# A gate matrix built in two halves of 64 key rows instead of four quarters of 32

**Profiler page.** The page is one execution under the profiler, slowest core; times in us unless marked ns, Lnnn a source line. Parts: engine busy times, 40 slices in busy tenths (PEclk is TensorE's granted clock), DMA queues, the critical chain, the costliest instruction groups (busy, mean ns, idle before and its releaser), DMA issues.

```text
span 2540.0 us, 42518 instructions
## 1 busy us (share of the span) xinstructions
PE 2290.8 (90%) x17474; PEld 1596.0 (63%) x17474; DVE 1772.4 (70%) x3479; ACT 469.8 (18%) x994; POOL 945.6 (37%) x777
## 2 busy tenths in 40 slices
PE   6999978787888879998798799999999999999997
PEld 3555547576666764344588677776776677775664
DVE  2111263265887876776898967898999888875777
ACT  2111233143334311001222110000011000000101
POOL 0000000001455642444410016666655666764653
PEclk9999989788999989999999599999999999999999
DMA  8341120501566764768870059999999999999997
GB/s 322 134 163 65 66 84 2 207 3 60 196 219 200 228 213 154 289 249 300 321 297 27 2 183 347 385 382 407 402 400 352 409 402 395 393 399 411 409 409 304
DMA packets 163932, 646.94 MB, mean 255 GB/s; under 512 B 21063, under 2 KB 21959, under 8 KB 158299
## 3 DMA queue, kind: packets, MB, share of 16 engines
q0 software_dynamic: 110592, 402.70, 42.3%
q1 hardware_dynamic: 53146, 241.52, 24.7%
HBM read 635.50 MB, written 8.65 MB: 254 GB/s over the span
## 4 chain that ended last, share of the span: by engine, by line
PE 60%; DVE 15%; DMA 12%; issue 6%; ACT 4%; POOL 2%; another core or an unknown queue 2%; SPq 0%; DVEq 0%; POOLq 0%; ACTq 0%
DMA arena<-in_peer_v,arena 9%; PE ps L1122 9%; PE ps L1133 8%; PE ps L613 7%; PE ps L1144 5%; PE ps L1098 4%; PE ps L1005 2%; DVE arena L2151 2%; PE ps L1038 2%; PE ps L1063 2%; PE ps L1048 2%; PE ps L617 2%; POOL arena L2331 1%; DMA arena<-in_peer_u,arena 1%
## 5 line engine op out<-in xcount | busy, mean ns | idle before, releaser
L1133 PE MATMUL ps<-arena 128*128 128x512 f32 x1024 | 466.3, 598 | 23.4 <-DVE arena L2190 20.7
L1122 PE MATMUL ps<-arena 128*128 128x256 f32 x2048 | 481.0, 389 | 0.0
L2331 POOL DMA_INDIRECT arena<-in_peer_u,arena x256 | 333.1, 1301 | 355.2 <-DVE arena L1939 189.7
L1122 PEld LDWEIGHTS ps<-arena 128*128 128x128 f32 x2048 | 392.6, 195 | 69.8 <-issue 19.8
L2331 POOL DMA_INDIRECT arena<-in_peer_v,arena x256 | 291.7, 1139 | 214.9 <-DVE arena L2151 148.4
L2319 POOL DMA_INDIRECT arena<-in_peer_u,arena x128 | 172.1, 1344 | 525.1 <-DVE arena L1939 323.9
L2151 DVE SCALAR_TENSOR_TENSOR arena<-arena 128x1024 f32<-128x1024 f32 x252 | 315.1, 1283 | 71.4 <-DMA arena<-in_peer_v,arena 70.0
L1133 PEld LDWEIGHTS ps<-arena 128*128 128x128 f32 x1024 | 194.7, 192 | 222.3 <-issue 212.2
L2146 DVE SCALAR_TENSOR_TENSOR arena<-arena 128x1024 bf16<-128x1024 f32 x256 | 303.0, 1222 | 34.0 <-DMA arena<-in_peer_u,arena 29.0
L1144 PEld LDWEIGHTS ps<-arena 128*128 128x128 bf16 x3072 | 206.2, 157 | 69.5 <-issue 46.4
L1144 PE MATMUL ps<-arena 128*128 128x32 bf16 x3072 | 209.0, 243 | 23.0 <-DVE arena L2183 22.1
(11 more groups left out here) (364 smaller groups left out, 3102.6 us busy)
## 6 DMA issues: line engine op xcount, KB each, us to landing
arena<-in_uT SPq DMA_DIRECT2D x128, 512.0 KB
arena<-in_peer_v SPq DMA_DIRECT2D x128, 512.0 KB
arena<-in_w_ada SPq DMA_DIRECT2D x12, 2048.0 KB, 13.0
arena<-in_peer_wq SPq DMA_DIRECT2D x12, 2048.0 KB, 9.2
arena<-in_w_in SPq DMA_DIRECT2D x6, 2048.0 KB, 8.2
arena<-in_w_out SPq DMA_DIRECT2D x4, 2048.0 KB, 9.5
arena<-in_peer_u,arena POOLq DMA_INDIRECT x384
arena<-in_peer_v,arena POOLq DMA_INDIRECT x384
```

The costliest lines, as they stand in the source:

```text
L1122: m = pe.matmul(ps[:, 4 + i % 2, 0:ND], us[i % UB][:, k, :], hTd[:, k, :], start=(k == 0), stop=(k == KD - 1))
L1133: m = pe.matmul(ps[:, 2 * r + c, :], sgel[:, i % SBUFS, P * r:P * r + P], vs[i % VB][:, 512 * c:512 * c + 512], start=(i == 0), stop=(i == ...
L2331: pool.indirect_dma_start(gring[:, n % RING, :], None, a[("peer_u", "peer_v")[e]][0], bass.IndirectOffsetOnAxis(ap=ids[:, t, m:m + 1], axi ...
```

**Old kernel.**

- measured time: 2508.87 us
- span of the profiled execution: 2540.0 us
- TensorE (PE) busy: 2290.8 us, 90%
- VectorE (DVE) busy: 1772.4 us, 70%
- DMA: 646.94 MB, mean 255 GB/s
- PE, first product L1122: 481.0 us, 2048 matmul records
- PE, second product L1133: 466.3 us, 1024 matmul records
- PE, gate groups L1144: 209.0 us, 3072 matmul records

**Computes.**

```python
q = (x @ p['peer_wq'][l]).reshape(T, PEER_HEADS, 2, PEER_HALF)
s = jnp.einsum('thpd,phkd->thpk', q, p['peer_keys'][l])
sv, si = lax.top_k(s, PEER_TOPK)
...
eidx = jnp.take_along_axis(cidx.reshape(...), pos, axis=-1)   # key row * 128 + key column
gate = jax.nn.softmax(top_s, axis=-1)
...
act = jax.nn.gelu(jnp.einsum('cd,ced->ce', xc, u_tab[ic]), approximate=False) * gc
return jnp.einsum('ce,ced->cd', act, v_tab[ic])
...
x = x + gate2 * peer(h, p, l)
y = rmsnorm(x, final_norm)
```

**Change tried.** The gate matrix is held as one buffer of 64 key rows. The first half is built ahead of the loop, the second half during tiles 1 to 61: its group k is written over the two key rows 2k and 2k+1 that `weigh` has finished with, and the last two groups go into spare room. A group now has 64 columns to a matmul and a copy of 512 elements. The gathered rows are given out evenly over tiles 7 to 126; before, 400 of them came by tile 95 and 112 after it. The buffers of the final norm move to other places, and the residual comes in two transfers.

```diff
-QI = 32
+QI = 64
+SPARE = 2
 GROUPS = ND // GRP
 NPART = NKEY // QI
...
 def rows_by(i):
-    return max(0, min(EARLY, (i - 7) * EARLY // 88)) + max(0, min(ROWS - EARLY, (i - 95) * (ROWS - EARLY) // 31))
+    return max(0, min(ROWS, (i - 7) * ROWS // 119))
 
 
 def groups_by(i):
-    return min(NPART * GROUPS, GROUPS + GROUPS * (i // QI) + min(GROUPS, (i % QI + 1) * 8 // 7))
+    second = (i + 1) // 2 if i < QI - 2 * SPARE else GROUPS - SPARE + i - (QI - 2 * SPARE) + 1
+    return GROUPS + min(GROUPS, second)
...
-        gmat = at(SB - 2 * QI * ND, 2 * QI, ND)
+        gmat = at(SB - QI * ND, QI, ND)
+        late = at(gmat.offset, GROUPS, QI, GRP)
...
-                    sp.dma_start(xr, spill).then_inc(S("ld_xr"), 16)
+                    sp.wait_ge(S("one_mm"), NPART * GROUPS)
+                    sp.dma_start(at(cand.offset, 4, D), spill[:, 0:4, :]).then_inc(S("ld_xr"), 16)
+                    sp.dma_start(xr[4], spill[:, 4, :]).then_inc(S("ld_xr"), 16)
...
-                if q >= 2:
-                    act.wait_ge(S("a_ok"), QI * (q - 1))
-                A(gmat[:, QI * (q % 2):QI * (q % 2) + QI, GRP * k:GRP * k + GRP], ps[:, 6 + g % 2, 0:QI * GRP].rearrange("p (t i) -> p i t", i=QI),
-                  ACT.Copy).then_inc(S("g_ev"), 1)
+                if q == 0:
+                    to = gmat[:, :, GRP * k:GRP * k + GRP]
+                elif k < GROUPS - SPARE:
+                    act.wait_ge(S("a_ok"), 2 * k + 2)
+                    to = late[:, k, :, :]
+                else:
+                    to = spare[:, k - (GROUPS - SPARE), :, :]
+                A(to, ps[:, 6 + g % 2, :].rearrange("p (t i) -> p i t", i=QI), ACT.Copy).then_inc(S("g_ev"), 1)
...
-                V.tensor_tensor(sgel[:, i % SBUFS, :], sgel[:, i % SBUFS, :], gmat[:, i % (2 * QI), :], ALU.mult).then_inc(S("a_ok"), 1)
+                v = sgel[:, i % SBUFS, :]
+                if i < QI:
+                    V.tensor_tensor(v, v, gmat[:, i, :], ALU.mult).then_inc(S("a_ok"), 1)
+                else:
+                    n = (GROUPS - SPARE) * GRP
+                    w = v[:, 0:n].rearrange("p (g c) -> p g c", c=GRP)
+                    V.tensor_tensor(w, w, late[:, 0:GROUPS - SPARE, i - QI, :], ALU.mult)
+                    w = v[:, n:ND].rearrange("p (g c) -> p g c", c=GRP)
+                    V.tensor_tensor(w, w, spare[:, :, i - QI, :], ALU.mult).then_inc(S("a_ok"), 1)
...
-            for d in range(2):
-                split_gates(d)
-                for g in range(d * GROUPS // 2, (d + 1) * GROUPS // 2):
-                    one_hots(g)
-                    if g % 4 == 3:
-                        first_stage(1, g // 2 - 1, g // 2 + 1)
+            split_gates(0)
+            split_gates(1)
+            for g in range(GROUPS):
+                one_hots(g)
+                if g % 4 == 3:
+                    first_stage(1, g // 2 - 1, g // 2 + 1)
```

More of the change, by code:

```diff
@@ L313, in program @@
         edd = tk0(2, 3, SLOTS)
+        spare = at(edd.offset, SPARE, QI, GRP)
+        assert edd.offset + SPARE * QI * GRP <= hv.offset + 3 * DR
         hbias = at(rw.at_ + DR, 2 * DR)[0:1, :]
@@ L324, in program @@
         half = lambda v, *dims: v.bitcast(mybir.dt.bfloat16).rearrange("p (a b c) -> p a b c", a=dims[0], b=dims[1], c=dims[2])
+        junk = hr(D).bitcast(mybir.dt.bfloat16).rearrange("p (a b) -> p a b", b=D)
+        one_j_at = hr.at_
         one_j = half(hr(2 * P * GRP // 2), 2, P, GRP)
-        one_i = [half(hr(3 * QI * GRP // 2), 3, QI, GRP) for _ in range(2)]
-        same_i = half(hr(QI * GRP // 2), 1, QI, GRP)
+        one_i = [half(hr(3 * QI * GRP // 2), 3, QI, GRP), half(at(gates.offset, 3 * QI * GRP // 2), 3, QI, GRP)]
+        assert gates.offset + 3 * QI * GRP // 2 <= gmat.offset
+        same_i = half(tk(QI * GRP // 2), 1, QI, GRP)
         iota8 = half(hr(P * GRP // 2), 1, P, GRP)
         slot5 = half(hr(5 * ND // 2), 5, 2, P)
-        junk = hr(D).bitcast(mybir.dt.bfloat16).rearrange("p (a b) -> p a b", b=D)
         us = [at(x.offset + i * D, KD, P) for i in range(UB)]
         vs = [at(x.offset + (UB + i) * D, D) for i in range(VB)]
-        xr = at(gmat.offset, NT, D)
-        fnorm = at(gmat.offset + NT * D, D)
-        yo = [at(gmat.offset + (NT + 1 + t if t < 2 else QI * ND // D + t - 2) * D, D) for t in range(NT)]
+        xr = [at(cand.offset + t * D, D) for t in range(4)] + [at(one_j_at, D)]
+        fnorm = at(one_j_at + D, D)
+        tmp_y = [at(one_j_at + 2 * D, D)] * 2 + [at(gmat.offset + t * D, D) for t in range(3)]
+        assert one_j_at + 3 * D <= hr.end and cand.offset + 4 * D <= sif.offset
         ring_at = SB - WBUF * KD * 512
@@ L541, in _ @@
                 dst = y_prompt[0] if t == 0 else y_sample[0, P * (t - 1):P * t, :]
-                sp.dma_start(dst, yo[t]).then_inc(S("out_state"), 16)
+                sp.dma_start(dst, xr[t]).then_inc(S("out_state"), 16)
             sp.wait_ge(S("out_state"), 16 * (16 + NT))
@@ L1463, in gates_out @@
                 q, k = divmod(g, GROUPS)
-                if q >= 2:
-                    act.wait_ge(S("a_ok"), QI * (q - 1))
-                A(gmat[:, QI * (q % 2):QI * (q % 2) + QI, GRP * k:GRP * k + GRP], ps[:, 6 + g % 2, 0:QI * GRP].rearrange("p (t i) -> p i t", i=QI),
-                  ACT.Copy).then_inc(S("g_ev"), 1)
+                if q == 0:
[6 more added lines that the diff above has]
+                A(to, ps[:, 6 + g % 2, :].rearrange("p (t i) -> p i t", i=QI), ACT.Copy).then_inc(S("g_ev"), 1)
             def fin_square(t):
                 act.wait_ge(S("x2_ok"), 2 * NLT + t + 1)
-                A(yo[t], xr[:, t, :], ACT.Square, accum_out=stat[:, t:t + 1]).then_inc(S("n2_sq"), 1)
+                A(tmp_y[t], xr[t], ACT.Square, accum_out=stat[:, t:t + 1]).then_inc(S("n2_sq"), 1)
             def fin_root(t):
@@ L2189, in weigh @@
                 dve.wait_ge(S("g_ev"), GROUPS * (i // QI + 1))
-                V.tensor_tensor(sgel[:, i % SBUFS, :], sgel[:, i % SBUFS, :], gmat[:, i % (2 * QI), :], ALU.mult).then_inc(S("a_ok"), 1)
+                v = sgel[:, i % SBUFS, :]
[7 more added lines that the diff above has]
+                    V.tensor_tensor(w, w, spare[:, :, i - QI, :], ALU.mult).then_inc(S("a_ok"), 1)
             def fin_sum(t):
                 if t == 0:
-                    dve.wait_ge(S("ld_xr"), 32)
+                    dve.wait_ge(S("ld_xr"), 48)
                 if t == 2:
@@ L2202, in fin_sum @@
                     of = h2[:, t, :]
-                rown.do(V.tensor_tensor(yo[t], of, g2bc[:, min(t, 1), :], ALU.mult))
+                rown.do(V.tensor_tensor(tmp_y[t], of, g2bc[:, min(t, 1), :], ALU.mult))
                 rown.settle()
-                V.tensor_tensor(xr[:, t, :], xr[:, t, :], yo[t], ALU.add).then_inc(S("x2_ok"), 1)
+                V.tensor_tensor(xr[t], xr[t], tmp_y[t], ALU.add).then_inc(S("x2_ok"), 1)
             def fin_mean(t):
@@ L2216, in fin_norm @@
                 rown.settle()
-                V.scalar_tensor_tensor(yo[t], xr[:, t, :], stat[:, 24 + t:25 + t], fnorm, ALU.mult, ALU.mult).then_inc(S("y_ok"), 1)
+                V.scalar_tensor_tensor(xr[t], xr[t], stat[:, 24 + t:25 + t], fnorm, ALU.mult, ALU.mult).then_inc(S("y_ok"), 1)
             def route_tile(t):
@@ L2277, in _ @@
                     if i == lo:
+                        rown.settle()
                         parts[t] = route_tile(t)
```

**Estimate beforehand.** TensorE and the DMA engines were taken to bound the tile loop: 44 us saved there, less 17 us for wider groups ahead of it, net 27 us, less 2 us for VectorE's waits, giving 2,484 us, range 2,466 to 2,503.

**After the run.** New time over old: 1.0127, so slower.

The changed kernel takes 2542.28 us (median; 2531.95 to 2547.44) against 2510.05 us for the kernel before (2508.07 to 2512.51): the ratio is 1.0127, with a 95% interval of 1.0100 to 1.0153. The forecast was 2,484 us, so the change went the other way.

What follows compares the result with a forecast made beforehand.

Steps and rivals of the forecast that it cites:

- I count 64 columns the same: Gate groups: 24 matmuls of 64 columns cost 1.51 us like 32 columns, taking 97 us off TensorE in the loop.
- the slope: Build ahead of the loop: 0.52 ns an element between 256 and 1024; VectorE's two widened operations grow 0.13 and 0.40 us.
- The DMA floor: Tile loop: 62 us for the first 8 tiles, then 388 MB in 949 us at 409 GB/s, about 1,011 us.
- the 44 us: Tile loop: gain expected, from 1,055 us to about 1,011 us, as it changes from TensorE's pace to the DMA's.
- The prediction's 1,011 us: Tile loop: its predicted length, about 62 us for the first 8 tiles and 949 us of DMA at 409 GB/s.
- its 406: Tile loop: 406 MB moved, as 128 x 1.05 MB dense, 512 x 0.52 MB gathered and 3 MB at the end.
- Even rows: Tile loop: 4.3 rows a tile ask 8.1 us of DMA, more than TensorE's 7.7 us with a group every second tile.
- The ceiling: DMA engines in the tile loop: at most 409 GB/s, the rate in the last stretch, which has no groups.
- The way to a slower end: Half-clock build costs 30 us, not 17; waiting transfers keep the loop at 390 GB/s or less: about 2,520 us; slower 0.08.

**Why the prediction was wrong.**

**The step that failed: "I count 64 columns the same".** The prediction took a gate group of 24 matmuls at 1.51 us whether a matmul has 32 or 64 columns, on the ground that issue and weight load set that time. With 64 columns a group took 2.92 us in the loop and 3.01 us ahead of it. That is the main cause of the slower kernel. In the one-hot buffer the columns of a matmul lie 16 bytes apart. With only TensorE's read changed, to columns that follow one another, a group took 1.42 us in the loop, and the changed kernel 2496.83 us where the kernel before took 2505.46 us: a ratio of 0.9957 instead of 1.0127. (The columns then hold other numbers and the gates come out different, so that run prices the read; a kernel that writes the one-hots in that order was not run.) Per matmul that is 121.7 ns (2.92 us / 24) with columns 16 bytes apart and 59 ns (1.42 us / 24) with columns in a row.

At 32 columns the spacing hardly showed: with the columns of the kernel before in a row a group took 1.41 us instead of 1.51 us, and the time did not measurably change. So a group of 64 columns does cost the same as one of 32, 1.42 and 1.41 us, but only with columns in a row. An estimate from these figures: about 1.9 ns a column (121.7 / 64) makes 61 ns for 32 columns, close to the 59 ns that a gate matmul takes with columns in a row, so the slow read hides there; at 64 columns it no longer does. The weights of these matmuls lie 16 bytes apart too, in every run, so whether 59 ns could fall further is open. The Trainium skill, on the page "SBUF — State Buffer", in the section "Door 1: The DMA port swizzle", says of SBUF's 16-byte lines that "each access that crosses to a new line pays a penalty". The trace agrees for TensorE's moving operand: 121.7 ns against 59 ns.

**What it did ahead of the loop.** The prediction added 17 us for VectorE's wider one-hots, and no more for TensorE. The stretch from the first matmul of the first product to the first of the second product grew by 33.8 us, from 86.9 to 120.7 us. With the columns in a row it was 98.4 us: so 22.3 us are the slow reads, and the other 11.5 us go with VectorE's wider operations. These took 418 and 958 ns, as forecast from the slope. That 17 us were too many fits VectorE's idle time: it was busy for 64.53 us of 70 before, and for 77.96 us of 80 with the columns in a row. In the changed kernel the slow reads made TensorE the pacer, at 92% busy, in a stretch in which the DMA engines moved 1 GB/s.

**What it did in the loop.** The prediction saw 97 us taken off TensorE and a loop that the DMA engines then pace at 409 GB/s, 44 us shorter. TensorE was relieved of 96 x 1.51 - 32 x 2.92 = 52 us. As long as groups were built (the loop's first half) TensorE still had no gap, and between 1500 and 2000 us the DMA engines ran at 371 to 402 GB/s; after that they were full at 409 GB/s and TensorE waited. So the loop, from the first to the last matmul of the second product, gained 3.5 us. With the columns in a row it gained 22.3 us (1061.7 to 1039.4 us), and there the DMA engines stood at 409 GB/s in most stretches.

**The DMA floor was set too low.** Even then 22 of the 44 us are missing. Stretches of the run with the columns in a row show where (start and end; length, busy us of PE, PEld, DVE, ACT and POOL, which is GpSimd; granted clock, DMA share, GB/s). The first line is the whole loop, the last its end:

```profile
1441.60:2481.00 1039.40, 949.59 (x3792) 620.43 (x3791) 816.30 (x1372) 84.26 (x180) 651.35 (x512) 0.98 0.99 389
...
1441.00:1471.00 30.00, 30.00 (x143) 20.67 (x142) 24.68 (x87) 2.73 (x6) 0.00 (x0) 1.00 0.42 141
1471.00:1501.00 30.00, 30.00 (x143) 20.67 (x142) 18.23 (x33) 5.60 (x9) 15.52 (x13) 1.00 0.86 317
...
1651.00:1681.00 30.00, 28.09 (x134) 19.43 (x134) 29.55 (x87) 2.73 (x6) 20.45 (x16) 1.00 1.00 382
1681.00:1711.00 30.00, 27.76 (x126) 18.05 (x125) 25.36 (x56) 2.35 (x5) 22.20 (x17) 0.94 0.96 358
...
1861.00:1891.00 30.00, 23.91 (x112) 15.78 (x112) 29.72 (x35) 4.62 (x7) 18.69 (x15) 0.89 0.86 316
...
2461.60:2481.00 19.40, 12.05 (x19) 4.64 (x18) 13.48 (x16) 2.63 (x4) 0.42 (x1) 0.74 0.44 176
```

The loop moved 404 MB (389 GB/s for 1039.4 us), which at 409 GB/s takes 988 us, so 51 us were lost:

- About 26 us in the first 60 us. Here the prediction was right: it had 18 MB moved by the end of the first 62 us, with what was loaded ahead, and 13.7 MB (30 us at 141 and 30 us at 317 GB/s) and 3.7 MB loaded ahead (five tiles of `u`, two of `v`) make 17.4 MB at 60 us.
- About 12 us in three later stretches, 27, 51 and 93 GB/s short of 409 GB/s. The prediction took off 2 us, for VectorE waiting for rows. In the first and the last of the three it was the other way round: VectorE, which frees the buffers of the gathered rows, was busy for 29.55 and 29.72 of 30 us, and GpSimd, which issues the gathers, waited for it for 9.1 and 10.4 us. That VectorE's work is the cause is argued from the trace; no run took it out.
- About 11 us in the last 19 us, at 176 GB/s: the last rows still have to be multiplied and added after they have landed. The prediction's sum ended with the last byte and had nothing for this.

The prediction's 1,011 us for the loop were thus 28 us too few: 12 us in the three stretches, 11 us at the end, and about 5 us for some 2 MB more than its 406. The figure that it subtracted from was off as well: it ended the loop of the kernel before at about 2512 us, for 1,055 us, while the last matmul of the second product starts at 2524.5 us, and between the first and the last of them that loop took 1061.7 us.

**Even rows.** The change gave the gathered rows out evenly over tiles 7 to 126, 4.3 a tile, and the prediction held that to fit the loop's new pace. That is right only where the DMA engines pace both halves. With the columns in a row, even rows or the former ones gave loops of 1039.4 and 1043.2 us. In the changed kernel, whose first half TensorE paced, the former rows shortened the loop from 1058.2 to 1046.3 us in the traces (the times, 1.0102 and 1.0127 of the kernel before, do not tell them apart). In the kernel before, even rows alone cost about 1% (2527.31 against 2505.46 us): its last tiles have no groups and were already at 409 GB/s.

**What was right, and what was luck.** The ceiling held: no 100 us of the loop of any run went above 410 GB/s, and in the second half the DMA engines did become the pacer. The way to a slower end that the prediction named had the right place, a build that costs more at TensorE and VectorE, and about the right cost (30 us named, 33.8 us measured). The size was luck, as it was put down to TensorE's half clock. The granted clock was 0.50 there, and yet a group took 3.01 us, against 2.92 us at full clock in the loop. It also named a loop held at 390 GB/s or less by transfers that wait on one another; the first half of the changed kernel's loop did run at 371 to 402 GB/s, but there TensorE had no gap. With the columns in a row the time came within 13 us of the forecast partly because two terms erred in opposite directions: 11.5 us in place of 17 us added ahead of the loop, 22.3 us in place of 44 us taken off it.

**What to carry to other kernels.**

Before a matmul gets more columns to save instructions, see how its operand lies in memory: a strided read can stay hidden in the time that a narrow matmul takes anyway and set the time of a wide one, and a row of a narrow matmul doesn't show it. When two engines bound a loop, work for one of them goes to the stretches that the other paces; spreading it evenly is right only if the same engine paces all of them.

**What the runs showed of the hardware.**

Reading 64 bf16 columns 16 bytes apart cost a matmul 121.7 ns at a granted clock of 1.00 (2.4 GHz) and 125.6 ns (6.03 us / 48) at 0.50 (1.2 GHz): TensorE's clock hardly entered. With 64 columns in a row it was 59 ns (1.42 us / 24) at 1.00, as with 32 in a row (1.41 us / 24), and 71 ns (1.70 us / 24) at about 0.50. With 32 columns 16 bytes apart it was 63 ns (1.51 us / 24) in the loop and 70 ns (1.68 us / 24, in the chain at 1424.19 us of the kernel before) at about half clock. The DMA engines' rate in full stretches was 409 GB/s whether the gathered rows came from `u` or from `v`: in the run with the columns in a row both at 1531 to 1591 us, where all of them come from `u`, and at 2372 to 2402 us, where all come from `v`.
